# One burst of 17 output tiles, state rows on ScalarE, and a new order of banks, down tiles and norms in a four-layer encoder trunk

**Profiler page.** How to read it: one execution, slowest core, us unless ns; L and a number is a source line. 1 busy time by engine, 2 the same in 40 slices (tenths; PEclk the granted TensorE clock), 3 DMA queues, 4 the chain that set the end, 5 groups by cost and what they waited for, 6 DMA issues and landing times.

```text
span 3230.8 us, 44736 instructions; the slowest of 8 cores (3200.6 to 3230.8 us)
## 1 busy us (share of the span) xinstructions
PE 2864.7 (89%) x14528; PEld 1437.1 (44%) x14528; DVE 1813.5 (56%) x2092; ACT 1301.3 (40%) x2046; POOL 1202.9 (37%) x1761
## 2 busy tenths in 40 slices
PE   4799999888999789988889989988898988997888
PEld 2453344454355334445436434445444533444543
DVE  3456664565356566466436667546634766745653
ACT  4564332343266444234227544323324643423332
POOL 2345432333255444233235634323314654422321
PEclk7777789999999999999999989999999998999999
DMA  8329464733633766653370658483346094736321
GB/s 187 77 61 227 105 115 110 150 60 53 146 78 61 208 131 107 148 106 60 79 178 1 163 145 148 98 166 59 59 111 126 13 230 106 140 97 133 60 53 69
DMA packets 223189, 357.49 MB, mean 111 GB/s; under 512 B 143664, under 2 KB 144560, under 8 KB 222960
## 3 DMA queue, kind: packets, MB, share of 16 engines
q0 software_dynamic: 45504, 164.12, 30.4%
q1 hardware_dynamic: 177456, 190.50, 21.3%
HBM read 415.79 MB, written 69.84 MB: 150 GB/s over the span
## 4 chain that ended last, share of the span: by engine, by line
PE 48%; DVE 19%; issue 14%; ACT 8%; POOL 7%; DMA 3%; DVEq 0%; POOLq 0%; ACTq 0%; SPq 0%
PE psum_all L600 20%; PE psum_all L620 13%; PE psum_all L533 12%; DVE sb_r L972 8%; ACT sb_r L792 6%; DVE sb_tp L880 2%; POOL sb_ss L1086 2%; POOL sb_r L1189 2%; DVE sb_r L954 2%; DVE sb_r L976 2%; POOL sb_x L1095 2%; DMA sb_h<-sb_hs 1%; DVE sb_hs L872 1%; PE psum_all L575 1%; DVE sb_r L958 1%
## 5 line engine op out<-in xcount | busy, mean ns | idle before, releaser
L637 PE MATMUL psum_all<-sb_h,sb_w 128*128 128x370 bf16 x4224 | 703.0, 324 | 121.6 <-DVE sb_r L976 115.0
L1189 POOL TENSOR_TENSOR sb_r<-sb_r 128x1024 bf16<-128x1024 f32 (+1 forms) x176 | 428.5, 2435 | 1015.2 <-DVE sb_r L976 576.2
L620 PE MATMUL psum_all<-sb_h,sb_w 128*128 128x512 bf16 x2816 | 671.7, 403 | 75.8 <-DVE sb_r L958 36.4
L600 PE MATMUL psum_all<-sb_w,sb_r 128*128 128x512 bf16 (+1 forms) x2992 | 664.7, 383 | 31.6 <-DVE sb_r L976 31.6
L637 PEld LDWEIGHTS psum_all<-sb_h,sb_w 128*128 128x128 bf16 x4224 | 407.1, 99 | 417.3 <-issue 192.3
L533 PE MATMUL psum_all<-sb_h,sb_w 128*128 128x368 bf16 (+2 forms) x3072 | 537.7, 333 | 45.1 <-DMA sb_h<-sb_hs 22.9
L620 PEld LDWEIGHTS psum_all<-sb_h,sb_w 128*128 128x128 bf16 x2816 | 286.0, 102 | 459.2 <-issue 221.8
L600 PEld LDWEIGHTS psum_all<-sb_w,sb_r 128*128 128x128 bf16 (+1 forms) x2992 | 289.7, 99 | 405.5 <-issue 79.0
L880 DVE SCALAR_TENSOR_TENSOR sb_tp<-psum_all,sb_ss,sb_g 128x1024 f32<-128x1024 f32 (+1 forms) x136 | 174.4, 1282 | 431.6 <-POOL sb_ss L1086 431.6
L533 PEld LDWEIGHTS psum_all<-sb_h,sb_w 128*128 128x128 bf16 x3072 | 310.9, 103 | 231.5 <-issue 48.5
L972 DVE SCALAR_TENSOR_TENSOR sb_r<-psum_all,sb_vec,sb_r 128x1104 f32<-128x1104 f32 (+2 forms) x220 | 246.3, 1136 | 261.0 <-ACT sb_r L792 261.0
(11 more groups left out here) (69 smaller groups left out, 2266.6 us busy)
## 6 DMA issues: line engine op xcount, KB each, us to landing
sb_w<-wts POOLq DMA_DIRECT2D x312, 512.0 KB, 9.7
res<-sb_x SPq DMA_DIRECT2D x112, 512.0 KB, 3.5
sb_x<-res SPq DMA_DIRECT2D x112, 512.0 KB, 5.1
sb_x<-xp SPq DMA_DIRECT2D x32, 512.0 KB, 5.9
sb_g<-gains SPq DMA_DIRECT2D x17, 512.0 KB, 7.8
yp<-sb_x SPq DMA_DIRECT2D x16, 512.0 KB, 2.9
sb_h<-sb_hs SPq DMA_TRANSPOSE x130, 3.2
res<-sb_x SPq DMA_DIRECT2D x7, 256.0 KB, 3.3
```

The lines of the kernel that those rows point to most:

```text
L600: m = pe.i.matmul(bank(2 * k + hf, 0, 512, p), src[kt].ap(a - base, a - base + p), w.ap(c0, c0 + 512), start=kt == 0, stop=kt == NPAIR - 1)
L620: m = pe.i.matmul(bank(ua_pair[l, i, t_] * 2 + c, 0, 512), w.ap(c0, c0 + 128), hv[kt].ap(512 * c, 512 * c + 512), start=kt == 0, stop=kt = ...
L637: m = pe.i.matmul(bank(k, 0, 370), w.ap(c0, c0 + 128), hv[kt].ap(a - 2, a + 368), start=kt == 0, stop=kt == KT - 1)
L1189: pool.i.tensor_tensor(dst, b_r[:, g:g + n], b_r[:, v:v + n], ALU.mult).then_inc(P_GATE.h, P_GATE.up((l, blk, i)))
```

**Starting point.**

| | before |
|---|---|
| time, median of 3 runs | 3212.51 us (3211.71 to 3225.8) |
| profiled execution: its time, and the span of its trace | 3232.35 us, 3230.8 us |
| spans of the 8 cores | 3200.6 to 3230.8 us |
| granted TensorE clock, cores 0 to 3 and 4 to 7 | 0.957 to 0.960, 0.937 to 0.942 |
| busy: PE, DVE, ACT, POOL | 2864.7, 1813.5, 1301.3, 1202.9 us |

**Task.**

```python
def layer(x, pool_buf, conv_buf, ffn_buf, offset, ...):
    h = rmsnorm(x, g_pre_mix)
    z = h @ w_in                                   # 1024 -> 2048, [v_pool | B | C | u]
    ya = pool_scale * (per-group linear of (trailing mean of v_pool - v_pool))
    yb = gb * causal_dwconv(gc * u, conv_buf, conv_w)
    mix = concat(head_rmsnorm(ya), head_rmsnorm(yb)) @ w_out
    x = x + rmsnorm(mix, g_post_mix)
    h = rmsnorm(x, g_pre_ffn)
    up, new_ffn = causal_dwconv(h @ w_up, ffn_buf, ffn_conv_w)   # 1024 -> 5632
    f = (silu(up[..., :D_FF]) * up[..., D_FF:]) @ w_down         # 2816 -> 1024
    x = x + rmsnorm(f, g_post_ffn)
    return x, new_pool, new_conv, new_ffn
```

**Modification.** The state rows are copied into PSUM by ScalarE, just ahead of its own copy of the tails. `BURST` goes from 12 to 17, so that all output tiles come ahead of the up products; in the burst ScalarE takes the root after its squares of a product (as Ln and Exp), and GpSimd keeps the root of the pre-norm. The down tiles of block b run as 16, 8, 9, ... 15 and no two tiles are joined at the end of a block; the up products of block b start with bank 6, and the down tiles of block b get pairs of banks by a list. In the z stage the pooling product stands one product later and the mean squares at the end of a part. SyncE issues the transposing DMA ahead of the next tile load. Weight slots are given by a table in order of reading (with `BURST` at 17 that order is the order of the unit numbers), and the weights of the up products are requested from the first pair on.

```diff
-BURST = 12
+BURST = 17
-    return [(l - 1, "d", 15 + p)] if p < 2 else []
+    return [(l - 1, "d", 15)] if p == 1 else []
+DA_TILES = tuple(range(8))
+DB_TILES = (16,) + tuple(range(8, 16))
+DB_PAIRS = (1, 2, 3, 0, 1, 2, 0, 1, 3)
+        def rooted(u, which):
+            if u[0] == "i" or (u[1] == "o" and u[2] < BURST and which == "post"):
+                return A_TRT, (u, which)
+            return P_RT, (u, which)
-                up_banks[i, t_] = [(3 * (2 * i + t_) + b) % 8 for b in range(3)]
+                up_banks[i, t_] = [(6 + 3 * (2 * i + t_) + b) % 8 for b in range(3)]
...
 # TensorE
-                        if p and m == 1:
+                        if p and m == 2:
                             pool_mix(l, p - 1)
-                        if p and m == 2:
-                            mean_squares(l, p - 1)
+                    if p:
+                        mean_squares(l, p - 1)
-                for t in range(6):
-                    down_products([(l, "d", t)], [k], False)
+                for t in DA_TILES:
+                    down_product((l, "d", t), k, t == DA_TILES[-1])
                     k = (k + 1) % 4
-                down_products([(l, "d", 6), (l, "d", 7)], [k, (k + 1) % 4], True)
-                k = 0
-                for t in range(8, 15):
-                    down_products([(l, "d", t)], [k], False)
-                    k = (k + 1) % 4
-                down_products([(l, "d", 15), (l, "d", 16)], [k, (k + 1) % 4], True)
+                for t, k in zip(DB_TILES, DB_PAIRS):
+                    down_product((l, "d", t), k, t == DB_TILES[-1])
...
 # ScalarE
+            def root(u, which):
+                act.wait_ge(A_SSQ, (u, which))
+                act.i.activation(out=ss(u, c + 1, p), in_=ss(u, c, p), func=AF.Ln,
+                                 bias=epsv.ap(0, 1, p)).then_inc(A_TLN.h, A_TLN.up((u, which)))
+                act.wait_ge(A_TLN, (u, which))
+                act.i.activation(out=ss(u, c + 1, p), in_=ss(u, c + 1, p), func=AF.Exp,
+                                 scale=-0.5).then_inc(A_TRT.h, A_TRT.up((u, which)))
 # ... in squares_post, behind the squares
+                if rooted(u, "post")[0] is A_TRT:
+                    root(u, "post")
 # ... in up_taps_b
-                act.wait_ge(D_ST, (l, i, t_))
+                act.i.activation(out=ps[:, base + 94:base + 96], in_=b_uo[:, so + 2:so + 4],
+                                 func=AF.Copy).then_inc(A_ST.h, A_ST.up((l, i, t_)))
+                act.wait_ge(A_ST, (l, i, t_))
...
 # VectorE
-            def sample_state(l, i, t_):
-                dve.wait_ge(U_MM, (l, "b", i, t_))
-                dve.i.tensor_copy(ps[:, base:base + 2], b_uo[:, so:so + 2]).then_inc(D_ST.h, D_ST.up((l, i, t_)))
-                    for t_ in range(2):
-                        sample_state(l, i, t_)
-                        up_older_taps_b(l, i, t_)
-                    for u in ub_late(l, i):
-                        pre_norm(u)
+                    up_older_taps_b(l, i, 0)
+                    if i == 0:
+                        pre_norm((l, "d", DA_TILES[-1]))
+                    up_older_taps_b(l, i, 1)
...
 # GpSimd
-                    pool.wait_ge(*release[q - NSLOT])
-                    k = q % NSLOT
+                        pool.wait_ge(*release[READ[q - NSLOT]])
+                    k = W_SLOT[q]
                 for t in range(2, BURST):
-                    root((l, "o", t), "post")
+                    root((l, "o", t - 1), "pre")
                     add((l, "o", t))
-                    root((l, "o", t - 1), "pre")
...
 # SyncE, in normed
+                if not is_final(u) and not by_pe(u):
+                    sp.wait_ge(D_HST, u)
+                    sp.i.dma_start_transpose(out=h3[:, :, a:a + p], in_=hst[k].ap(0, D, p)).then_inc(
+                        H_IN[k].h, H_IN[k].up(u))
+                if u[0] != "i":
                     load_x(USE_AT[u] + NXS - 2)
```

More of the change, by code:

```diff
@@ L206, in norm_order @@
             us += ua_late(l, i)
[L207 to L211, removed]
+        us += [(l, "d", t) for t in DA_TILES + DB_TILES[:-1]]
+    return us + [(L - 1, "d", DB_TILES[-1])]
 NORMS = norm_order()
 NORM_AT = {u: i for i, u in enumerate(NORMS)}
-POSTS = [(l, k, t) for l in range(L) for k in "od" for t in range(NT)]
+POSTS = [(l, k, t) for l in range(L) for k in "od" for t in (range(NT) if k == "o" else DA_TILES + DB_TILES)]
 POST_AT = {u: i for i, u in enumerate(POSTS)}
@@ L238, in unit_no, with slots_of_units @@
     return l * NU + {"z": 0, "o": 8, "ua": 12, "da": 34, "ub": 45, "db": 67}[kind] + i
+def slots_of_units():
+    read = []
+    for l in range(L):
+        z = [unit_no(l, "z", i) for i in range(8)]
+        ua = [unit_no(l, "ua", i) for i in range(NPAIR)]
+        read += z + ua[:NT - BURST] + [unit_no(l, "o", i) for i in range(4)] + ua[NT - BURST:]
+        read += [unit_no(l, "da", i) for i in range(NPAIR // 2)]
+        read += [unit_no(l, "ub", i) for i in range(NPAIR)] + [unit_no(l, "db", i) for i in range(NPAIR // 2)]
+    slot = list(range(NSLOT))
+    for q in range(NSLOT, L * NU):
+        slot.append(slot[read[q - NSLOT]])
+    return read, slot
+READ, W_SLOT = slots_of_units()
 def unit_source(q):
@@ L580, in out_product, with down_product @@
                         release[unit_no(l, "o", ui)] = (O_MM, u)
[L582 to L589, removed]
+            def down_product(u, k, give_back):
+                l, _, t = u
+                blk, src, base = ("a", act_a, 0) if t < 8 else ("b", act_b, HB)
+                a, p = tile_col(t)
+                pairs_of[u] = k
+                own(2 * k, D_POST, u)
+                own(2 * k + 1, D_POST, u)
                 for ui in range(NPAIR // 2):
                     q = unit_no(l, "d" + blk, ui)
[L592 to L603, removed]
+                    pe.wait_ge(W_IN[W_SLOT[q]], q)
+                    w = wslot[W_SLOT[q]]
+                    for kt in (2 * ui, 2 * ui + 1):
+                        pe.wait_ge(P_GATE, (l, blk, kt))
+                        for hf in range(2):
+                            c0 = kt % 2 * D + hf * 512
+                            m = pe.i.matmul(bank(2 * k + hf, 0, 512, p), src[kt].ap(a - base, a - base + p),
+                                            w.ap(c0, c0 + 512), start=kt == 0, stop=kt == NPAIR - 1)
                     if give_back and ui < NPAIR // 2 - 1:
@@ L606, in down_products @@
                         release[q] = (D_UNIT, q)
-                    elif give_back:
-                        release[q] = (O_MM, us[-1])
+                m.then_inc(O_MM.h, O_MM.up(u))
+                if give_back:
+                    release[q] = (O_MM, u)
             def up_product_a(l, i, t_):
@@ L612, in up_product_a @@
                 k = (2 * i + t_) % 4
-                w = wslot[q % NSLOT]
-                pe.wait_ge(W_IN[q % NSLOT], q)
+                w = wslot[W_SLOT[q]]
+                pe.wait_ge(W_IN[W_SLOT[q]], q)
                 for c in range(2):
@@ L681, in run_pe @@
                     up_product_b(l, i, 1)
-                k = 0
-                for t in range(8, 15):
-                    down_products([(l, "d", t)], [k], False)
-                    k = (k + 1) % 4
-                down_products([(l, "d", 15), (l, "d", 16)], [k, (k + 1) % 4], True)
+                for t, k in zip(DB_TILES, DB_PAIRS):
+                    down_product((l, "d", t), k, t == DB_TILES[-1])
         ua_pair = {}
         def run_act(act):
+            def root(u, which):
+                p = rows(u)
+                c = 2 if which == "post" else 0
+                act.wait_ge(D_INIT, 0)
+                act.wait_ge(A_SSQ, (u, which))
[4 more added lines that the diff above has]
+                                 scale=-0.5).then_inc(A_TRT.h, A_TRT.up((u, which)))
             def squares_post(u):
@@ L710, in squares_pre @@
                                  scale=1.0 / 32, accum_out=ss(u, 0, p)).then_inc(A_SSQ.h, A_SSQ.up((u, "pre")))
[L711 to L718, removed]
+                if rooted(u, "pre")[0] is A_TRT:
+                    root(u, "pre")
             def turned_copy(u, k):
@@ L837, in run_act @@
                         squares_pre(u)
-                for t in range(6):
+                for t in DA_TILES[:-1]:
                     squares_post((l, "d", t))
                     squares_pre((l, "d", t))
-                squares_post((l, "d", 6))
-                squares_post((l, "d", 7))
+                squares_post((l, "d", DA_TILES[-1]))
                 for i in range(NPAIR):
                     up_taps_b(l, i, 0)
+                    if i == 0:
+                        squares_pre((l, "d", DA_TILES[-1]))
                     up_taps_b(l, i, 1)
                     silu(l, "b", i)
-                    for u in ub_late(l, i):
-                        squares_pre(u)
-                for t in range(8, 15):
+                for t in DB_TILES[:-1]:
                     squares_post((l, "d", t))
```

(93 more changed lines are left out.)

36 lines of the change are left out of this document (16 added, 20 removed).

**Forecast.** The prediction took TensorE to bound the kernel as a whole, with other engines setting the pace where the change acts. Its terms, 132 + 72 + 30 + 4 = 238 us, led to 2975 us, likely between 2910 and 3070 us.

**After the run.** The kernel now needs 10.1% less time.

The kernel takes 2886.89 us, median of four executions (2883.03 to 2907.52), where it took 3213 us. The ratio is 0.8988, with a 95% interval of 0.8929 to 0.9047: faster by 326 us.

What follows compares the result with a forecast made beforehand.

Steps and rivals of the forecast that it cites:

- The step that failed: Up products of block b: TensorE busy 168.3 of 204 us, some 33 of the 35.7 idle us back per layer.
- the second term: Burst and mixed stretch: roots on ScalarE shorten the three-engine loop; 18 of 27.4 idle us back, 72 us in four layers.
- The first term: Up products of block b: state copy on ScalarE brings back some 33 of 35.7 idle us a layer, 132 in four.
- The third term: Z stage: later placing and other banks meet waits for pooled operand and last post-norm; 30 of 58 us back.
- The tail: End of the kernel: one tail tile fewer gives a few us, say 4.
- The way to the other side: Burst: DMA traffic of seventeen tiles in a row adds 60 us a layer, ending near 3215 us; chance of slower 0.03.

**Why the direction was right and the size too small.**

The kernel takes 2887 us where 2975 us was forecast, below the range of 2910 to 3070 us: a gain of 326 us where 238 was forecast. A layer runs as z products, output products, up and down products of block a and up and down products of block b, and the four terms of the forecast go by these stages. The main cause of the outcome is the state copy's move from VectorE to ScalarE: alone, put into the kernel before, it made it 144 us faster (3213 to 3070 us), and taken back out of the changed kernel it cost 132 us (2887 to 3019 us). The mechanism was forecast as it is. In the up products of block b, which come as 22 pairs or 44 halves in a layer, VectorE's copy of two rows of convolution state for a half stood behind the older taps of the half before, and ScalarE's tap waited for it; each half cost this loop 4.35 us, 1.44 of them VectorE idle. On ScalarE the copy and the tap run beside VectorE's passes, and TensorE idles 10.4 us in layer 1's whole stage with the copy alone and 0.4 with the whole change, in place of some 38.

**The step that failed is that the forecast counted TensorE's idle time alone and took its busy time as fixed.** It said so for the up products of block b: of 204 us TensorE is busy 168.3, and some 33 of the 35.7 idle us come back. But the same 14528 matmuls took 101 us less busy time after the change. Set beside the forecast, in us over four layers (core 2 before, core 3 after):

```
                                 forecast   idle time gone   busy time gone   together
up products of block b                132              148               39        188
outputs and up products of block a     72               32               16         49
z and down products of block b         30               36               46         82
tail, and the start                     4                3                0          3
sum                                   238              219              101        321
```

(The spans of these two cores differ by 321 us.) The idle time came out near the forecast in sum, in part by luck: the second term was more than twice too large, and the first and the third were too small even so.

**The first term, 132 us for the up products of block b, was too small: the stages lost 188 us.** In layer 1 the stage took 213.6 us from its first product, 175.8 of them busy, and 166.2 after, 165.8 of them busy. A part of those 10 us is the short stops themselves: with the copy put back alone the same products took 172.3 us of busy time, at a mean granted clock of 1.00. The rest, some 3.5 us, is left for the clock, whose mean over this stage was 0.96 before; no run tried the clock apart. The trace of before held a better floor than the busy time: the down products of block a run without a wait at a clock of 1.00 (the level of 2.4 GHz), 352 matmuls of 512 columns in 76.0 us, or 216 ns each; for 1056 matmuls of 370 columns that makes an estimate of 165 us (1056 x 216 ns x 370/512). Going by it, the term would have been 49 us a layer, 195 in all. Not all of the 35.7 idle us were the copy's, either: the last 7 of them are the wait of the first down product for its banks, which is told below. Of the 188 us, the copy alone gave 139 (856 to 717 us); putting the old banks back costs 26; the other 23 us come with the rest of the change and were not tried apart.

**The second term, 72 us for the output burst, was too large, and its reason fell.** It held that roots on ScalarE shorten the loop through three engines, and that all up products then run as they do without output tiles among them. The output tiles with the up products of block a gained 49 us over four layers, but not through the length of the burst: with 12 tiles in it in place of 17 the changed kernel took 2881.6 us, the same within its uncertainty. The waits only change place: on one core of each, 40.5 us ahead of output products and 26.7 ahead of up products with 17, 18.7 and 47.9 with 12. What gave the 49 us, the roots on ScalarE, the earlier weights or the transposes ahead of the loads, was not tried apart and stays open. Some of the missing part is shown: an odd tile's addition on GpSimd now starts together with VectorE's pre-norm, which then takes 3.3 in place of 1.28 us; with all additions on VectorE these stages fell by some 17 to 23 us more.

**The third term, 30 us in the z stage and at its hand-over, was too small: the z stages lost 45 us and the down products of block b 37.** The prediction counted half of two waits, 38.8 us of the pooling product for its operand and 19.4 us of a layer's first z product for the last post-norm, which ends the stage of the down products. The first fell to 11.8 us and the second to nothing; a new wait of the z products for weights, 14.9 us, took some of it back. More than half of the 82 us is busy time, 28.5 us in z and 17.4 in the down products, where in layer 1 the mean granted clock went from 0.96 to 1.00. With the old z order the z stages take 36 us more.

One row that lies in the first term's stage was left out of the forecast: before, the first down product of block b waited 7.9 us in each layer, 31.6 in all, for the taps of the last up product, whose banks it took over.

```profile
PE psum_all L600 <- DVE sb_r L976: 31.6, 4, 7.9
```

The new list of pairs gives it other banks, and that wait is gone. With the old banks the changed kernel takes about 2936 us, 49 us more, and the waits at both ends of the stage of the down products come back, some 5 and 6.5 us each. What the new order of the tiles did there was not tried apart.

**The tail, 4 us, was about right:** behind TensorE's last product 14.0 us were left before and 11.7 after.

**The way to the other side did not come.** It was that the DMA traffic of seventeen tiles in a row stretches the burst by 60 us a layer. The DMA engines are 1.07 busy in the burst of the changed kernel at 237 GB/s, where they were 0.96 busy at 243 GB/s, yet the stage got shorter: 237 us in place of 249 in layer 1.

The sum of what was shown alone is 144 us for the copy, 49 for the banks and 28 for the z order. These are not strictly additive, and some 100 us of the gain are told only by the stage they lie in.

**What to carry to other kernels.**

Where an engine runs in program order, a tiny operation can close the largest loop: the copy took 0.15 us, but it stood behind another half's long passes and a second engine waited for it. Look for the short instruction that hands over between engines, and give it to the one that waits for it. To price a stage freed of its waits, take the rate of a stage that has none, not the busy time inside the waiting one: here 101 of 321 us were busy time that went with the waits. When a wait is found at one hand-over of PSUM banks, read the waits at all of them, and see which stage's window each of them falls into.

**What was not expected of the hardware.**

VectorE's pre-norm of a tile of 128 x 1024 takes 1.28 us by itself. In the burst of the changed kernel the timeline shows it first so, and then behind an addition on GpSimd:

```profile
965.44 1.28 DVE L892 SCALAR_TENSOR_TENSOR sb_hs<-sb_x,sb_ss,sb_g 128x1024 bf16<-128x1024 f32 x1
...
968.46 2.35 POOL L1105 TENSOR_TENSOR sb_x<-sb_x,sb_tp 128x1024 f32<-128x1024 f32 x1
...
968.60 3.30 DVE L892 SCALAR_TENSOR_TENSOR sb_hs<-sb_x,sb_ss,sb_g 128x1024 bf16<-128x1024 f32 x1 [0.69 <-POOL sb_ss L1096]
```

GpSimd starts 0.14 us earlier and keeps its 2.35 us, to 970.81; VectorE ends at 971.90, 1.09 us after that, so it stood nearly still until the addition was done. Both read two operands from SBUF. The Trainium skill says so in its page "SBUF — State Buffer", section "Who interferes with whom": a VectorE instruction with two SBUF inputs contends with a GpSimd instruction that reads SBUF, and the ports that the two share are an exclusive lock, so that the one that comes second is blocked, not slowed. The trace agrees, with 3.30 in place of 1.28 us.

The other surprise was of the clock. Over the up products of block b its mean rose from 0.96 to 1.00, but the short stops of 0.43 us between the halves are not what had held it down: in the middle of that stage the kernel before ran at 1.00 with them. The clock was lower near the two ends, where TensorE idled longer: 5.7 us up to 1381.99 and 3.8 us up to 1395.60 in the first line, and the 7.9 us ahead of the first down product in the last.

```profile
1379.00:1400.00 21.00, 14.20 (x66) 7.71 (x67) 12.49 (x16) 6.94 (x11) 3.79 (x4) 0.76 0.90 193
1400.00:1562.00 162.00, 143.43 (x880) 83.37 (x878) 103.35 (x127) 65.72 (x101) 57.03 (x37) 1.00 0.36 59
1562.00:1569.70 7.70, 0.00 (x0) 0.03 (x1) 5.70 (x7) 2.25 (x3) 1.67 (x3) 0.62 0.42 68
```

With the copy put back on VectorE the stops were there again, and that layer's whole stage ran at 1.00. What the stops cost at a clock of 1.00 is busy time: 163 ns for a matmul in the middle line (143.43 us over 880), and 157 ns in the changed kernel (165.85 us over 1056).
